# Second head's scores behind the filler and the first turn in two attentions

## The chip, the cores and the metric

One core of one Trainium2 chip runs the whole kernel. The metric is the device time of one execution in microseconds; the kernel before took 1680.92 us, the median of three runs (1678.32 to 1681.75).

## The reference, cut to what matters

```python
def attend(q, k, v, mask=None, sink=None):
    s = jnp.einsum('bqhgd,bkhd->bhgqk', q, k).astype(jnp.float32) * (HEAD_DIM ** -0.5)
    if mask is not None:
        s = jnp.where(mask, s, NEG)
    m = jnp.max(s, axis=-1, keepdims=True)
    if sink is not None:
        sk = sink.astype(jnp.float32)[None, :, :, None, None]
        m = jnp.maximum(m, sk)
    e = jnp.exp(s - m)
    den = jnp.sum(e, axis=-1, keepdims=True)
    if sink is not None:
        den = den + jnp.exp(sk - m)
    p = (e / den).astype(v.dtype)
    return jnp.einsum('bhgqk,bkhd->bqhgd', p, v)
```

Two layers: the even one has windowed attention with a sink (8 heads, 2 key heads; 512 latent and 256 context tokens), the odd one global attention (16 heads, 4 key heads; 512 queries against 768 keys). Each layer ends in a gated convolutional feed-forward part.

## The kernel before

A group of an attention is four query heads that share one key head, for one tile of 128 queries. Its work is written down as tokens: S0 to S3 are a head's scores on TensorE and their maximum on VectorE, E the exponential on ScalarE, D the denominator on VectorE and the normalization on GpSimd, C the turn (transposition) of one key tile of the *previous* group's four heads, with its split into a high and a low part on ScalarE and VectorE, and F a slot for a filler. Behind each turn follows the product with the values of the turn two before it, and behind a group's last product its output (O). Each engine takes the tokens in the order of the list. A filler is a piece of work for TensorE that is independent of the group: conditioning products (A) or pieces of the output projection (W); in the first attention nearly every slot is filled, in the second about half, from the middle of the sixth group on. There are two score buffers, so S of head h waits for the exponential of head h-2; the first turn waits for the normalization of the previous group's fourth head; a turn waits for the low part of the turn two before. The first attention has 12 groups of 2, 4 or 5 key tiles, the second 16 groups of 6.

Of the kernel before, what the change touches and what calls it, by code (L numbers as in the profile page):

```python
# [71 lines left out]
def attention_groups(l):  # L72
# [5 lines left out]
    for n in range(LAT_T):  # L78
# [2 lines left out]
    return out + [(j, n, ctx, {}) for n in ctx for j in range(B_KV)]  # L81


INTERLEAVE = ("S0 S1 F E0 D0 C S2 E1 C F D1 C C E2 S3 F D2 C E3 D3 F C".split(),
              "S0 S1 F E0 D0 C C S2 F E1 D1 C C E2 S3 F D2 C C E3 D3".split())


OUT_DONE = (4, 3)
# [15 lines left out]
def fill_steps(l):  # L104

    if l == 0:
        at, slot = fill_ada()
        at.setdefault(3, []).append(("H", 0, 0))  # L110
        at.setdefault(7, []).append(("H", 1, 0))
        at[slot - 8].append(("H", 2, 0))
        at[slot - 6].append(("H", 3, 0))
        for n in range(OUT_DONE[0]):
            for u in range(4):
                at.setdefault(slot + 5 * n + u, []).append(("W", n, (2 * u, 2 * u + 1)))
            at.setdefault(slot + 5 * n + 4, []).append(("Y", n, 0))
        return at
    at = {3 * u + 1: [("H", u, 0)] for u in range(4)}
    for n in range(OUT_DONE[1]):  # L120
        first = 3 * (C_KV * n + 5) + 2
        for k in range(KC):
            at.setdefault(first + k, []).append(("W", n, (k,)))
        at.setdefault(first + KC + 1, []).append(("Y", n, 0))
    return at
# [6 lines left out]
def attention_steps(groups, order, fill):  # L132

    steps, turned = [], []
    slots = order.count("C")
    filled = 0

    def product():  # L140

        g, i = turned.pop(0)
        steps.append(("V", g, i))
        if i == len(groups[g][2]) - 1:
            steps.append(("O", g, 0))

    for g in range(len(groups) + 1):
        n = len(groups[g - 1][2]) if g else 0
        at = {c * slots // n: c for c in range(n)}
        slot = 0  # L150
        for token in order:
            if token == "C":
                if slot in at:
                    steps.append(("T", g - 1, at[slot]))
                    turned.append((g - 1, at[slot]))
                    if len(turned) > BEHIND:
                        product()
                slot += 1
            elif token == "F":
                steps += fill.get(filled, [])  # L160
                filled += 1
            elif g < len(groups):
                steps.append((token[0], g, int(token[1])))
    assert filled > max(fill)
    while turned:
        product()
    return steps
# [16 lines left out]
def hybrid_backbone_kernel(nc, x_in, c, ctx_in, c_ctx, ada_w, ada_b, mix_pre_g, mix_post_g, ffn_pre_g,  # L184
# [4 lines left out]
    with es:  # L189
# [1021 lines left out]
        def attn_setup(l):  # L1211
            groups = attention_groups(l)
            first = [0]
            for g in groups:
                first.append(first[-1] + len(g[2]))
            return groups, attention_steps(groups, INTERLEAVE[l], fill_steps(l)), first

# [894 lines left out]
```

## Time and profile before

| | |
|---|---|
| time, median of 3 runs | 1680.92 us |
| the profiled execution's own time | 1683.92 us |
| its span in the profile | 1682.1 us |
| PE busy | 1528.1 us (91%) |
| DVE busy | 972.9 us (58%) |
| ACT busy | 723.8 us (43%) |
| POOL busy | 616.6 us (37%) |
| first scores to last scores, first attention | 168.9 to about 304 us |
| first scores to last scores, second attention | 1085.8 to about 1256 us |
| mean granted TensorE clock | 0.966 of full speed |

PE is TensorE, DVE VectorE, ACT ScalarE, POOL GpSimd. From 1108 to 1160 us, inside the second attention, PE was busy 46.05 of 52 us, DVE 42.59, ACT 40.49 and POOL 31.07, at a granted clock of 1.00. Line 1335 is the scores, 1349 the turn, 1360 and 1362 the products with the values, 1389 the exponential, 1400 and 1451 the high and low part of the turned probabilities, 1445 the maximum in the second attention, 1459 the output on DVE, 1496 the normalization.

### The profile page before, as it was taken

What the parts mean: (1) busy time and instruction counts of PE and PEld (TensorE: products, weight loads), DVE (VectorE), ACT (ScalarE), POOL (GpSimd) and SP (SyncE); (2) the same over time, 40 slices, a digit from 0 to 9 for tenths busy, and PEclk for the clock granted to TensorE, in tenths of its full rate; (3) what the DMA queues carried; (4) which work ended last, traced back from release to release, by engine and by line L of the source; (5) the groups of instructions that cost most, each with busy time, mean ns of one, the idle gap of its engine ahead of it and who ended that gap; (6) DMA issues with size and microseconds to landing.
All of it is one profiled execution on the core that took longest, in us unless ns stands there. A gap on an engine that the chain in (4) does not pass through costs nothing.

```text
span 1682.1 us, 22280 instructions
## 1 busy us (share of the span) xinstructions
PE 1528.1 (91%) x7584; PEld 1221.8 (73%) x7584; DVE 972.9 (58%) x1457; ACT 723.8 (43%) x1234; POOL 616.6 (37%) x537
## 2 busy tenths in 40 slices
PE   6988788889999999999999687789988899999998
PEld 1777456677888888887888466567776688887886
DVE  2457577458668766633344656578775544444355
ACT  3432466534323333223353633277773544443453
POOL 1351344242222222222333625264541444443444
PEclk9999899899999999999999898899999899999999
DMA  9130850104355434401112212010001233332222
GB/s 337 34 94 1 281 170 2 50 15 140 117 155 175 128 106 129 123 32 51 65 63 70 63 38 63 14 50 1 1 1 51 73 91 99 100 96 67 80 95 100
DMA packets 129136, 143.86 MB, mean 86 GB/s; under 512 B 7160, under 2 KB 95484, under 8 KB 129064
## 3 DMA queue, kind: packets, MB, share of 16 engines
q1 hardware_dynamic: 129064, 142.91, 26.9%
q8 instruction: 44, 0.72, 0.2%
q14 instruction: 28, 0.23, 0.0%
HBM read 140.79 MB, written 2.10 MB: 85 GB/s over the span
## 4 chain that ended last, share of the span: by engine, by line
PE 76%; DVE 10%; ACT 5%; POOL 4%; issue 3%; DMA 2%; SPq 0%; POOLq 0%; DVEq 0%; ACTq 0%
PE ps L461 21%; PE ps L462 21%; PE ps L463 21%; PE ps L1349 3%; PE ps L1335 2%; PE ps L1360 2%; DVE hT_lo L780 2%; ACT pT_hi L1400 1%; DVE hT_hi L778 1%; ACT prob L1389 1%; PE ps L1362 1%; DMA start_w<-in_ada_w_dram 1%; DVE o_tmp L1459 1%; PE ps L665 1%; POOL w_lo L453 1%
## 5 line engine op out<-in xcount | busy, mean ns | idle before, releaser
L453 POOL TENSOR_TENSOR w_lo<-raw,w_hi 128x1024 fp32r<-128x1024 f32 (+1 forms) x192 | 368.5, 1921 | 650.4 <-ACT w_hi L446 650.4
L461 PE MATMUL ps<-hT_hi,w_hi 128*128 128x512 f32 (+1 forms) x1072 | 383.3, 358 | 5.9 <-DVE hT_lo L780 5.0
L462 PE MATMUL ps<-hT_lo,w_hi 128*128 128x512 f32 (+1 forms) x1072 | 380.9, 355 | 0.0
L463 PE MATMUL ps<-hT_hi,w_lo 128*128 128x512 f32 (+1 forms) x1072 | 378.4, 353 | 0.0
L446 ACT ACTIVATE w_hi<-raw 128x1024 fp32r<-128x1024 f32 (+1 forms) x200 | 172.6, 865 | 183.5 <-PE ps L463 161.2
L461 PEld LDWEIGHTS ps<-hT_hi,w_hi 128*128 128x128 f32 x1072 | 202.5, 189 | 45.4 <-DVE hT_lo L780 8.6
L463 PEld LDWEIGHTS ps<-hT_hi,w_lo 128*128 128x128 f32 x1072 | 201.8, 188 | 29.8
L462 PEld LDWEIGHTS ps<-hT_lo,w_hi 128*128 128x128 f32 x1072 | 202.5, 189 | 27.7
L1961 DVE TENSOR_TENSOR g_lo<-act_g,g_hi 128x768 fp32r<-128x768 f32 (+1 forms) x84 | 106.7, 1277 | 165.5 <-ACT g_hi L1911 164.2
L461 PE MATMUL ps<-w_hi,g_hi 128*128 128x512 f32 x420 | 166.3, 396 | 3.5 <-DVE g_lo L1961 3.0
L463 PE MATMUL ps<-w_hi,g_lo 128*128 128x512 f32 x420 | 163.7, 390 | 0.0
L462 PE MATMUL ps<-w_lo,g_hi 128*128 128x512 f32 x420 | 163.7, 390 | 0.0
L1496 POOL TENSOR_SCALAR prob<-prob,small 128x768 f32<-128x768 f32 (+3 forms) x112 | 89.4, 801 | 140.8 <-DVE small L1424 140.8
L1451 DVE TENSOR_TENSOR pT_lo<-ps,pT_hi 128x512 fp32r<-128x512 f32 x140 | 95.9, 689 | 52.2 <-ACT pT_hi L1400 51.2
L461 PE MATMUL ps<-w_hi,hT_hi 128*128 128x512 f32 (+1 forms) x288 | 112.7, 391 | 7.9 <-DVE hT_lo L780 4.1
L1816 DVE SCALAR_TENSOR_TENSOR conv_b<-ps,convw,conv_b 128x511 f32<-128x511 f32 (+1 forms) x63 | 39.7, 658 | 127.1 <-ACT conv_b L1766 126.8
L1389 ACT ACTIVATE prob<-ps,small 128x768 f32<-128x768 f32 (+3 forms) x112 | 88.7, 792 | 51.9 <-DVE small L1441 33.4
L462 PE MATMUL ps<-w_lo,hT_hi 128*128 128x512 f32 (+1 forms) x288 | 108.2, 376 | 0.0
L463 PE MATMUL ps<-w_hi,hT_lo 128*128 128x512 f32 (+1 forms) x288 | 108.2, 376 | 0.0
L594 DVE SCALAR_TENSOR_TENSOR ada_acc_up<-ada_w_up,cstat,ada_acc_up 128x1024 f32<-128x1024 f32 x84 | 107.2, 1317 | 0.8
L1400 ACT ACTIVATE pT_hi<-ps 128x512 fp32r<-128x512 f32 x140 | 82.7, 597 | 54.5 <-PE ps L1349 52.6
L1766 ACT ACTIVATE conv_a<-ps,convb,convw 128x768 f32<-128x768 f32 (+1 forms) x42 | 37.2, 886 | 157.1 <-PE ps L463 156.9
(230 smaller groups left out, 2512.4 us busy)
## 6 DMA issues: line engine op xcount, KB each, us to landing
raw<-in_ffn_w_up_dram SPq DMA_DIRECT2D x84, 512.0 KB, 3.9
ada_w_up<-in_ada_w_dram SPq DMA_DIRECT2D x48, 512.0 KB, 4.1
raw<-in_ffn_w_down_dram SPq DMA_DIRECT2D x84, 256.0 KB, 2.6
ada_w<-in_ada_w_dram SPq DMA_DIRECT2D x32, 512.0 KB, 5.2
start_w<-in_ada_w_dram SPq DMA_DIRECT2D x8, 1024.0 KB, 10.8
raw<-in_c_w_qkv_dram SPq DMA_DIRECT2D x12, 512.0 KB, 3.6
raw<-in_ab_w_in_dram SPq DMA_DIRECT2D x8, 512.0 KB, 4.0
raw<-in_ab_w_out_dram SPq DMA_DIRECT2D x8, 512.0 KB, 3.8
```

Of the source, the lines that this page charges most:

```text
L446: nc.scalar.activation(w_hi[:, unit_slot(phase, m), 0:width], raw[:, n % RAW, 0:width], ACT.Copy).then_inc(hi_split, 1)
L453: by.tensor_tensor(w_lo[:, slot, 0:width], raw[:, n % RAW, 0:width], w_hi[:, slot, 0:width].bitcast(F32), ALU.subtract).then_inc(lo_split, 1)
L461: nc.tensor.matmul(outp, s_hi, m_hi, start=first, stop=False, skip_group_check=True)
L462: nc.tensor.matmul(outp, s_hi, m_lo, start=False, stop=False, skip_group_check=True)
L463: return nc.tensor.matmul(outp, s_lo, m_hi, start=False, stop=last, skip_group_check=True)
L594: op = nc.vector.scalar_tensor_tensor(out=acc[:, v, :], in0=w, scalar=f, in1=acc[:, v, :], op0=ALU.mult, op1=ALU.add)
L1349: mm = nc.tensor.transpose(bank(4 + cg % 2)[:, h * P:(h + 1) * P], probs(l)[:, g % 2, h, i * P:(i + 1) * P], ident[:, :])
L1389: nc.scalar.activation(probs(l)[:, g % 2, i, 0:W], scores(l, h, W), ACT.Exp, bias=negm[:, h:h + 1], scale=SCALE if l == 0 else 1.0, accum_ ...
L1400: nc.scalar.activation(pT_hi[:, cg % PT, :], bank(4 + cg % 2), ACT.Copy).then_inc(s(f"pT_hi{l}"), 1)
L1451: nc.vector.tensor_tensor(pT_lo[:, cg % PT, :], bank(4 + cg % 2), pT_hi[:, cg % PT, :].bitcast(F32), ALU.subtract).then_inc(s(f"pT_lo{l}"), 1)
L1496: nc.gpsimd.tensor_scalar(pr, pr, rden[:, h:h + 1], 1.0, ALU.mult, ALU.mult).then_inc(s(f"prob_norm{l}"), 1)
L1961: nc.vector.tensor_tensor(g_lo[:, m, 0:T], act_g[:, bass.ds(i * 3 + m, 1), 0:T].rearrange("p a n -> p (a n)"), g_hi[:, m, 0:T].bitcast(F32 ...
```

## The change

In both lists the second head's scores S1 stand behind the first F and the first C. In the list of the first attention the second F moves from between the second C and the third C to between S1's E0 D0 and the second C, and S3 stands before E2; in that of the second attention the second F stands behind E1 D1, and S3 before E2.

```diff
-INTERLEAVE = ("S0 S1 F E0 D0 C S2 E1 C F D1 C C E2 S3 F D2 C E3 D3 F C".split(),
-              "S0 S1 F E0 D0 C C S2 F E1 D1 C C E2 S3 F D2 C C E3 D3".split())
+INTERLEAVE = ("S0 F C S1 E0 D0 F C S2 E1 D1 C C S3 E2 F D2 C E3 D3 F C".split(),
+              "S0 F C S1 E0 D0 C S2 E1 D1 F C C S3 E2 F D2 C C E3 D3".split())
```

## Rows read from the trace of the kernel before

**Rows 1.** Timeline, second attention: start us, us, engine, line, operation [idle before, releaser].

```profile
1104.94 0.85 PE L1335 MATMUL ps<-kT,qT 128*128 128x512 f32 x4
...
1106.20 0.97 PE L1335 MATMUL ps<-kT,qT 128*128 128x512 f32 x4 [0.41 <-ACT prob L1389]
...
1106.44 0.91 POOL L1496 TENSOR_SCALAR prob<-prob,small 128x768 f32<-128x768 f32 x1 [0.95 <-DVE small L1424]
...
1107.41 0.66 PE L1349 MATMUL ps<-ident,prob 128*128 128x128 f32 x4 [0.23 <-POOL prob L1496]
...
1113.87 0.63 PE L1349 MATMUL ps<-ident,prob 128*128 128x128 f32 x4 [0.32 <-DVE pT_lo L1451]
```

**Rows 2.** Page, costliest groups: busy us, mean ns of one, idle before.

```profile
L461 PE MATMUL ps<-hT_hi,w_hi 128*128 128x512 f32 (+1 forms) x1072 | 383.3, 358 | 5.9 <-DVE hT_lo L780 5.0
```

**Rows 3.** Timeline of TensorE, first attention, a group with fillers.

```profile
232.81 0.92 PE L1335 MATMUL ps<-k0T,q0T 128*128 128x256 f32 x6 [0.23 <-ACT prob L1389]
...
233.78 1.06 PE L1252 MATMUL ps<-ada_w,cstat 128*32 128x512 f32 x8
```

## The prediction

> TensorE bounds the attentions only loosely: it is busy for most of a group, and the rest is waits at the head of the group and on the chain through ScalarE, VectorE and GpSimd. The change acts on the head. No work is added or removed; the second head's scores move behind the first turn, and one filler moves ahead of that turn.
>
> In the second attention the first scores run from 1104.94 for 0.85 us. TensorE then waits 0.41 us for the previous group's last exponential, issues the second scores, waits 0.23 us more, and starts the turn at 1107.41, released by GpSimd's normalization of 0.91 us that began at 1106.44 [rows 1]. None of this chain depends on the second scores, so without a filler the turn can't start earlier. The second scores (0.97 us at most) no longer hide in the wait and come after it: up to 0.9 us lost in a group. A filler of three matmuls at 0.36 us or less [rows 2] takes part of the hole, which leaves a loss of 0.1 to 0.5 us. VectorE's maximum over the second scores is late too. Some of the delay is absorbed, since later in the group the turn waits 0.32 us for VectorE anyway [rows 1]. I count 0.35 us over 16 groups, 5.6 us.
>
> In the first attention the filler lasts 1.06 us and covers both the 0.23 us wait for the exponential and most of the normalization [rows 3]; the head is about even. Over 12 groups I count -1 to +2 us. Without gain there the sum is 1680.9 + 5.6, say 1686 us.
>
> The strongest way to the other side: the matrix engine's wait for the exponential vanishes under the filler in both attentions, and the slack of VectorE absorbs the later second scores. At 0.23 us in 12 groups and 0.1 to 0.4 us in the 8 filled groups of the second attention, less what the others lose, that gives about 1677 us.
>
> I predict 1685.5 us, range 1678 to 1693. Chance of faster by over 0.2% 0.18, within 0.2% 0.27, slower 0.55.

## The result, and the profile after

The kernel with the change took 1700.08 us (median of 4 runs, 1699.02 to 1702.38) against 1681.34 us before on the same chips. The ratio is 1.0121, with a 95% interval from 1.0106 to 1.0135: slower by about 1.2%, some 19 us where 4.6 us were forecast, and outside the range of 1678 to 1693 us.

The page after: the span, the busy times, and the group that answers to [rows 2].

```profile
span 1697.1 us, 22280 instructions
...
PE 1525.1 (90%) x7584; PEld 1224.6 (72%) x7584; DVE 969.2 (57%) x1457; ACT 724.7 (43%) x1234; POOL 615.8 (36%) x537
...
L461 PE MATMUL ps<-hT_hi,w_hi 128*128 128x512 f32 (+1 forms) x1072 | 383.7, 358 | 7.0 <-DVE hT_lo L780 6.1
```

The instructions are as many as before. TensorE is busy 3.0 us less (1528.1 us before), and no engine is busy more than 2.8 us longer (PEld, TensorE's weight loads), so the 15.0 us between the two spans (1682.1 and 1697.1) are time in which TensorE waits. Nearly all of it lies in the second attention. From the start of its first scores to the start of its last product with the values it lasts from 1085.76 to 1270.14 before (184.4 us) and from 1087.22 to 1285.09 after (197.9 us): 13.5 us more. The other 1.5 us are there when it begins.

Timeline after, second attention, the rows that answer to [rows 1] (start us, us, engine, line, operation, idle before and its releaser):

```profile
1109.10 0.87 PE L1335 MATMUL ps<-kT,qT 128*128 128x512 f32 x4
...
1110.61 0.91 POOL L1496 TENSOR_SCALAR prob<-prob,small 128x768 f32<-128x768 f32 x1 [0.62 <-DVE small L1424]
...
1111.57 0.65 PE L1349 MATMUL ps<-ident,prob 128*128 128x128 f32 x4 [1.59 <-POOL prob L1496]
...
1112.51 0.87 PE L1335 MATMUL ps<-kT,qT 128*128 128x512 f32 x4
...
1113.22 0.60 PE L1349 MATMUL ps<-ident,prob 128*128 128x128 f32 x4
...
1118.60 0.63 PE L1349 MATMUL ps<-ident,prob 128*128 128x128 f32 x4 [0.19 <-DVE pT_lo L1451]
```

Count from the group's first scores. The first turn starts 2.47 us behind them, as it did before (1104.94 to 1107.41 in [rows 1]). But it now ends one wait of 1.59 us, where two waits of 0.41 and 0.23 us stood around the second scores. These scores run behind the turn, so the second turn comes 1.65 us after the first (1111.57 to 1113.22) and not 0.96 us (1107.41 to 1108.37 before):

```profile
1108.37 0.60 PE L1349 MATMUL ps<-ident,prob 128*128 128x128 f32 x4
```

TensorE's waits in the second attention (window 1084 to 1290; who waited for whom: us in total, times, longest), before:

```profile
PE ps L1335 <- ACT prob L1389: 9.7, 18, 2.3
...
PE ps L1349 <- POOL prob L1496: 3.5, 8, 1.6
```

and after:

```profile
PE ps L1349 <- POOL prob L1496: 22.5, 16, 2.5
...
PE ps L1335 <- ACT prob L1389: 3.1, 2, 2.3
```

19.0 us more at the first turn, 6.6 us less at the scores: 12.4 us more of waits, next to a growth of 13.5 us.

The longest of these waits, 2.49 us, is at the start of the attention. After, GpSimd's weight split (L429) stands one head later in the first group than before:

```profile
1096.07 2.36 POOL L429 TENSOR_TENSOR hT_hi<-raw,hT_hi 128x1024 fp32r<-128x1024 f32 x1
...
1098.41 1.78 POOL L1496 TENSOR_SCALAR prob<-prob,small 128x768 f32<-128x768 f32 x2
...
1100.25 1.12 PE L1349 MATMUL ps<-ident,prob 128*128 128x128 f32 x4 [2.49 <-POOL prob L1496]
```

The two normalizations begin as the split ends, and the second of them releases the turn. Before, the same split began at 1092.13, between the normalizations of the first and the second head.

A group with three fillers, before:

```profile
1147.81 0.87 PE L1335 MATMUL ps<-kT,qT 128*128 128x512 f32 x4
1149.07 0.97 PE L1335 MATMUL ps<-kT,qT 128*128 128x512 f32 x4 [0.40 <-ACT prob L1389]
1149.88 0.40 PE L461 MATMUL ps<-hT_hi 128*128 128x512 f32 x1
...
1150.59 0.60 PE L1349 MATMUL ps<-ident,prob 128*128 128x128 f32 x4
...
1151.49 0.60 PE L1349 MATMUL ps<-ident,prob 128*128 128x128 f32 x4
...
1159.01 0.39 PE L1335 MATMUL ps<-kT,qT 128*128 128x512 f32 x1
```

and after:

```profile
1156.14 0.86 PE L1335 MATMUL ps<-kT,qT 128*128 128x512 f32 x4
1156.83 0.40 PE L461 MATMUL ps<-hT_hi 128*128 128x512 f32 x1
...
1158.61 0.66 PE L1349 MATMUL ps<-ident,prob 128*128 128x128 f32 x4 [0.92 <-POOL prob L1496]
...
1159.56 0.87 PE L1335 MATMUL ps<-kT,qT 128*128 128x512 f32 x4
1160.27 0.60 PE L1349 MATMUL ps<-ident,prob 128*128 128x128 f32 x4
...
1167.77 0.39 PE L1335 MATMUL ps<-kT,qT 128*128 128x512 f32 x1
```

The turn comes 0.31 us sooner behind the first scores (2.47 us, not 2.78), since the filler now sits in the hole; the second turn comes 0.76 us later behind the first (1.66, not 0.90). The group goes from 11.20 to 11.63 us.

The granted clock also falls twice inside the second attention after. Stretches in us from the span's start, then busy us of PE, PEld, DVE, ACT, POOL, and the granted clock:

```profile
1120.00:1123.00 3.00, 1.29 (x8) 0.84 (x6) 2.29 (x4) 1.48 (x3) 3.00 (x3) 1.00 0.14 38
1123.00:1126.00 3.00, 2.88 (x12) 2.49 (x13) 0.82 (x2) 1.48 (x3) 0.06 (x1) 0.62 0.40 145
...
1236.00:1240.00 4.00, 1.82 (x12) 1.38 (x11) 2.64 (x6) 2.59 (x7) 1.81 (x2) 0.97 0.00 0
1240.00:1243.00 3.00, 3.00 (x11) 2.61 (x12) 0.69 (x1) 1.48 (x3) 0.00 (x0) 0.50 0.00 0
```

Before, the granted clock is 1.00 from 1103 to 1262 us. Both kernels begin this attention at 0.50; the clock rises to 1.00 at about 1098.5 us before, 12.7 us behind the first scores, and at about 1103.1 us after, 15.9 us behind them.

In the first attention a group of five key tiles. Before:

```profile
219.65 0.80 PE L1335 MATMUL ps<-k0T,q0T 128*128 128x256 f32 x6
...
222.79 0.65 PE L1349 MATMUL ps<-ident,prob 128*128 128x128 f32 x4
...
231.64 0.81 PE L1335 MATMUL ps<-k0T,q0T 128*128 128x256 f32 x6
```

and after, answering to [rows 3]:

```profile
217.29 0.81 PE L1335 MATMUL ps<-k0T,q0T 128*128 128x256 f32 x6
...
218.16 1.06 PE L1252 MATMUL ps<-ada_w,cstat 128*32 128x512 f32 x8
219.93 0.66 PE L1349 MATMUL ps<-ident,prob 128*128 128x128 f32 x4 [0.71 <-POOL prob L1496]
...
220.89 0.80 PE L1335 MATMUL ps<-k0T,q0T 128*128 128x256 f32 x6
```

The second scores (220.89) no longer wait, but the turn waits 0.71 us for the normalization, which it did not do before (222.79). This group goes from 11.99 us (219.65 to 231.64 before) to 12.64 us (217.29 to 229.93).

### The profile page after: what moved, and what is told of

It is laid out like the page before. It is cut to its first block, busy times and chain, and to the rows that moved or that the text cites. A ratio compares the mean times of both kernels' runs of the same rounds, so it can differ in the third digit from the quotient of the medians.

```text
span 1697.1 us, 22280 instructions
## 1 busy us (share of the span) xinstructions
PE 1525.1 (90%) x7584; PEld 1224.6 (72%) x7584; DVE 969.2 (57%) x1457; ACT 724.7 (43%) x1234; POOL 615.8 (36%) x537
## 4 chain that ended last, share of the span: by engine, by line
PE 74%; DVE 10%; ACT 5%; POOL 5%; issue 3%; DMA 2%; SPq 0%; POOLq 0%; DVEq 0%; ACTq 0%
PE ps L461 21%; PE ps L462 21%; PE ps L463 20%; PE ps L1349 3%; PE ps L1335 2%; POOL prob L1496 1%; ACT pT_hi L1400 1%; ACT prob L1389 1%; PE ps L1360 1%; DVE hT_lo L780 1%; DVE hT_hi L778 1%; DMA start_w<-in_ada_w_dram 1%; PE ps L1362 1%; DVE o_tmp L1459 1%; PE ps L665 1%
## 5 line engine op out<-in xcount | busy, mean ns | idle before, releaser
L1349 PE MATMUL ps<-ident,prob 128*128 128x128 f32 x560 | 88.1, 281 | 28.3 <-POOL prob L1496 27.0
L1349 PEld LDWEIGHTS ps<-ident,prob 128*128 128x128 f32 x560 | 66.8, 143 | 59.4 <-POOL prob L1496 42.0
## 6 DMA issues: line engine op xcount, KB each, us to landing
start_w<-in_ada_w_dram SPq DMA_DIRECT2D x8, 1024.0 KB, 10.2
```

Of the source, the lines that this page charges most:

```text
L1349: mm = nc.tensor.transpose(bank(4 + cg % 2)[:, h * P:(h + 1) * P], probs(l)[:, g % 2, h, i * P:(i + 1) * P], ident[:, :])
```

## The experiments

Each kernel was timed beside the kernel before; the first four ran on one chip, the last two on another. The diffs show only the lists. A ratio stands with its 95% interval. "Length" is the time from the start of the second attention's first scores to the start of its last product in the profile: 184.4 us before, 197.9 us with the change.

It helps to write a list down for one engine. On TensorE the second attention's list reads S0 S1 F C C S2 F C C S3 F C C before and S0 F C S1 C S2 F C C S3 F C C after, so S1 is all that moved there. E0 D0 moved behind the first turn on ScalarE and VectorE. The second F moved only against E1 D1, which matters where it carries a weight split on ScalarE and GpSimd, in the first four groups. The swap of S3 and E2 changes no engine's order, as the two run on different engines.

### The new list in the second attention only

```diff
+INTERLEAVE = ("S0 S1 F E0 D0 C S2 E1 C F D1 C C E2 S3 F D2 C E3 D3 F C".split(),
+              "S0 F C S1 E0 D0 C S2 E1 D1 F C C S3 E2 F D2 C C E3 D3".split())
```

> The new list in the second attention alone, the old one in the first. If nearly all of the loss lies in the second attention, as the profile after has it (its first scores start 1.5 us later, its last ones 15 us later), this kernel takes 1695 to 1699 us, some 13 to 17 us over the kernel before, whatever the cause inside the list. If the two attentions share the loss by their share of groups (12 and 16), it takes about 1691 us.

1695.29 us against 1682.04, ratio 1.0080 (1.0063 to 1.0097); length 197.9 us, 13.5 more than before. Most of the loss is the second attention's: 13.3 us by the medians.

### The new list in the first attention only

```diff
+INTERLEAVE = ("S0 F C S1 E0 D0 F C S2 E1 D1 C C S3 E2 F D2 C E3 D3 F C".split(),
+              "S0 S1 F E0 D0 C C S2 F E1 D1 C C E2 S3 F D2 C C E3 D3".split())
```

> The new list in the first attention alone. The profile after has the start of the second attention 1.5 us later, so 1682 to 1685 us if the first attention costs only that; about 1690 us if the losses are shared by groups.

1685.41 us against 1682.04, ratio 1.0020 (1.0009 to 1.0032). The first attention costs 3.4 us by the medians, a little over what was expected; the sum of the two, 16.6 us, is near the whole.

### S1 back ahead of the first turn

```diff
-"S0 F C S1 E0 D0 F C ...", "S0 F C S1 E0 D0 C ..."
+"S0 F S1 C E0 D0 F C ...", "S0 F S1 C E0 D0 C ..."
```

> The new lists, but with S1 put back ahead of the first turn (S0 F S1 C): the first filler still leads it, and the second filler stays where the change put it. Theory A (the second scores behind the first turn are the loss: that turn is released by GpSimd's normalization at a fixed time after the last exponential, and 0.7 us of scores no longer fit in front of it): the kernel comes back to 1677 to 1684 us. Theory B (the loss comes from the second filler's new place, which in the first groups also puts a 2.4 us weight split on GpSimd one head later): it stays at 1695 us or more.

1692.73 us against 1682.04, ratio 1.0067 (1.0050 to 1.0084); length 192.4 us. (The diff is against the kernel with the change.) Neither theory holds: the loss is 10.7 us in place of 18.7, so only 8 us or so came back, and the rows show why. Timeline of the second attention, a group with fillers, of this kernel:

```profile
1156.81 0.86 PE L1335 MATMUL ps<-kT,qT 128*128 128x512 f32 x4
...
1158.20 0.86 PE L1335 MATMUL ps<-kT,qT 128*128 128x512 f32 x4
...
1159.27 0.66 PE L1349 MATMUL ps<-ident,prob 128*128 128x128 f32 x4 [0.21 <-POOL prob L1496]
...
1160.46 0.89 ACT L1389 ACTIVATE prob<-ps,small 128x768 f32<-128x768 f32 x1
...
1161.50 0.97 PE L1335 MATMUL ps<-kT,qT 128*128 128x512 f32 x4 [0.20 <-ACT prob L1389]
```

The turn again comes 2.46 us behind the first scores. But E0 stands behind that turn's copy in the list (C E0), so the first exponential starts only at 1160.46, and the third scores, which take over its buffer, wait for it (the row at 1161.50). The change thus moves a second thing that its description does not name: the first exponential on ScalarE. The last two runs take the two apart.

### The old place of the second filler, S1 and E0 D0 behind the first turn

```diff
+INTERLEAVE = ("S0 F C S1 E0 D0 S2 E1 C F D1 C C E2 S3 F D2 C E3 D3 F C".split(),
+              "S0 F C S1 E0 D0 C S2 F E1 D1 C C E2 S3 F D2 C C E3 D3".split())
```

> The old lists with S1 alone moved behind the first F and the first C; the second filler keeps its old place. Theory A: 1694 to 1701 us, the whole loss or nearly. Theory B: 1680 to 1686 us.

S1 is not the only token that moves here: in "C S1 E0 D0" the first exponential stands behind the first turn too, as in the whole change. What this kernel leaves out is the second filler's new place. It took 1699.72 us against 1682.04, ratio 1.0103 (1.0086 to 1.0120), near the whole change (1.0121). Length 194.6 us, 10.2 more than before, and TensorE's wait at the turns from 1084 us on is

```profile
PE ps L1349 <- POOL prob L1496: 21.1, 16, 2.2
```

The rest of its loss lies in the first attention, where a group of five key tiles takes 13.06 us (223.31 to 236.37) against 12.64 with the whole change and 11.99 before. There the second filler stays between the second and third turn, and the third scores wait again (0.23 us). So the second filler's new place is no cause of the loss in the first attention; in the profile it takes some of it back. In the second attention a group with fillers takes 11.63 us in this kernel and with the whole change alike; the 3.3 us between the two lengths are the clock, which drops here once and there twice, and the first two groups, where the first turn waits 1.37 us here (at 1106.53) and 2.49 there.

### Only E0 D0 behind the first turn, second attention

```diff
-"S0 S1 F E0 D0 C C S2 F E1 D1 C C E2 S3 F D2 C C E3 D3"
+"S0 S1 F C E0 D0 C S2 F E1 D1 C C E2 S3 F D2 C C E3 D3"
```

> The kernel before, with only E0 D0 of the second attention's list moved behind the first turn (S0 S1 F C E0 D0 C S2); S1 and all fillers keep their old places, the first attention is untouched. Theory A (the scores S1 behind the turn are the loss) leaves this kernel at 1681 to 1684 us. Theory C (the change also puts the first exponential behind the first turn's copy on ScalarE, so the third scores, which need its buffer, are held back) gives 1687 to 1692 us, the 8 us that the profile of the run with S1 put back shows in the second attention.

1687.03 us against 1680.00, ratio 1.0040 (1.0025 to 1.0055); length 191.9 us, 7.5 more. A group with fillers of this kernel:

```profile
1149.22 0.86 PE L1335 MATMUL ps<-kT,qT 128*128 128x512 f32 x4
...
1150.55 1.92 DVE L1445 TENSOR_REDUCE small<-ps 128x1 f32<-128x768 f32 x2
...
1152.63 0.60 ACT L1400 ACTIVATE pT_hi<-ps 128x512 fp32r<-128x512 f32 x1 [2.20 <-PE ps L1349]
...
1153.13 0.90 ACT L1389 ACTIVATE prob<-ps,small 128x768 f32<-128x768 f32 x1
...
1154.16 0.97 PE L1335 MATMUL ps<-kT,qT 128*128 128x512 f32 x4 [0.20 <-ACT prob L1389]
```

The exponential starts at 1153.13, and the third scores come 4.94 us behind the first; in the kernel before the exponential started at 1150.11, 2.30 us behind the first scores, and the third scores came 4.58 us behind them (1147.81 to 1152.39). The Trainium skill, "TensorE: Matmul & The Clock Gate", section "Architectural detail: the array is 16× 32×32, not 1× 128×128", says that ScalarE and VectorE take their instructions strictly first in, first out. The trace agrees: two maxima ran from 1150.55 for 1.92 us, so the one that E0 needs had ended by about 1151.5, and yet ScalarE stood idle for 2.20 us until the copy of the turn at 1152.63, which comes first in its list.

### S1 behind the turn, E0 D0 ahead of it, second attention

```diff
-"S0 S1 F E0 D0 C C S2 F E1 D1 C C E2 S3 F D2 C C E3 D3"
+"S0 F E0 D0 C S1 C S2 F E1 D1 C C E2 S3 F D2 C C E3 D3"
```

> The second attention's list of the kernel before, with S1 behind the first F and the first turn, but E0 D0 kept ahead of that turn (S0 F E0 D0 C S1 C S2); the first attention is untouched. Theory A: the loss of the run with S1 alone moved, about 10 us in the second attention by its profile, stays: 1690 to 1695 us. Theory C: it goes, 1681 to 1685 us. If either move alone is enough to fill the slack, both kernels of this call are slow.

1690.79 us against 1680.00, ratio 1.0062 (1.0040 to 1.0084); length 196.4 us, 12.0 more, with two clock drops. A group with fillers:

```profile
1148.95 0.86 PE L1335 MATMUL ps<-kT,qT 128*128 128x512 f32 x4
...
1151.42 0.66 PE L1349 MATMUL ps<-ident,prob 128*128 128x128 f32 x4 [0.92 <-POOL prob L1496]
...
1152.37 0.87 PE L1335 MATMUL ps<-kT,qT 128*128 128x512 f32 x4
1153.08 0.60 PE L1349 MATMUL ps<-ident,prob 128*128 128x128 f32 x4
...
1160.59 0.40 PE L1335 MATMUL ps<-kT,qT 128*128 128x512 f32 x1
```

11.64 us a group, the same as with the whole change (11.63), though the exponential is early. So in a group with fillers the place of S1 alone gives the whole loss, and once S1 is behind the turn, E0 adds nothing: the third scores then stand behind the second ones, which gives the exponential its time. The place of E0 costs only where S1 is ahead.

## Why the kernel got slower, and what the prediction got right and wrong

Some words first. A group of the attention takes four heads. Their scores are S0 to S3 on TensorE, their exponentials E0 to E3 on ScalarE. A turn (C) is TensorE's transposition of one key tile of the previous group's probabilities, and a filler (F) is independent work for TensorE, which only about half of the places in the second attention have.

The main cause: the second head's scores used to fill the time in which the first turn must wait. That turn is released by GpSimd's normalization of the previous group's last head, and its time does not depend on the second scores: in the second attention, in a group without a filler at its head, it starts 2.47 us after the group's first scores both before and after. Behind it the scores cost TensorE their full 0.7 us, and the hole in front of it stays open. TensorE's waits for that normalization in the second attention rose from 3.5 to 22.5 us, its waits for exponentials at the scores fell from 9.7 to 3.1 us, and the attention took 197.9 us in place of 184.4. A kernel with S1 behind the filler and the turn in the second attention, all else of its list kept in order, took 1690.8 us against 1680.0 us, an interval of 0.4% to 0.8% slower. In the 14 groups after the first two, and without what the clock took, its profile shows 7.9 us of loss in all, the same as that of the whole change.

Point by point:

- *The side and the chain.* The forecast was slower, by the second attention, because the turn cannot start earlier and the second scores lose their cover. That held: the turn's delay behind the first scores is 2.47 us before and after where no filler stands ahead of it, and the new list in the second attention alone cost 13.3 us (1695.3 against 1682.0 us).
- *The size, the step that failed.* The prediction priced a group of the second attention at 0.35 us, from "up to 0.9" without filler and "0.1 to 0.5" with one, less a part that later waits would absorb: 5.6 us over 16 groups. The attention grew by 13.5 us. The price was too low: the 14 groups after the first two lost 7.9 us without the clock's part, 0.56 us each and not 0.35. With a filler at its head a group lost 0.42 to 0.49 us (11.20 to 11.63 in one), the top of the stated band: the filler brought the turn 0.31 us earlier, the scores put 0.76 us behind it, and next to nothing was absorbed. Without one a group went from 10.74 to 11.33 us and another from 10.96 to 11.69: 0.59 and 0.73 us. The wait of 0.32 us for VectorE that was to absorb the delay only shrank to 0.19. The rest of the 13.5 us is 2.9 us of clock, for which the sum had no term, and 2.7 us in the first two groups. The sum is also 1686.5 us, which was told as 1686 and forecast as 1685.5.
- *The clock, missing in the sum.* Before, the granted clock was 1.00 through these groups. After, it fell twice from 1.00 to 0.50, that is from 2.4 to 1.2 GHz, behind stretches in front of a turn in which TensorE had been busy only 1.29 of 3 us and 1.82 of 4 us. The two groups hit took 12.86 and 13.22 us where a kernel with the change but the second filler in its old place, and no drop at those places, has 11.53 and 11.68: 2.9 us together. The Trainium skill, "TensorE: Matmul & The Clock Gate", section "What's actually happening", says that "the default state is throttled, and activity releases the throttle"; that agrees with drops that appear only where the wait at the turn has grown. The profiles of the three other kernels that have S1 behind the turn in the second attention show one or two such drops each behind its first groups, those of the two that have S1 ahead of it none. That the longer wait is what brings a drop is read from this pattern and not tested; a wait of 2.18 us in the same profile brought none.
- *The first exponential, put at nothing.* The new list also puts the first exponential, E0, behind the first turn. Moved alone in the second attention it cost about 7 us (1687.0 against 1680.0 us), because ScalarE copies the turn before it starts the exponential, and the third scores wait for that buffer. With S1 behind the turn it is hidden: a group with fillers takes 11.64 us with E0 early and 11.63 with E0 late. With S1 put back ahead of the turn and E0 left late the kernel still took 1692.7 us against 1682.0. The two losses do not add, as each uses up the same slack.
- *The first attention.* -1 to +2 us were counted, with the filler covering the wait for the exponential and most of the normalization, and 0 went into the sum. The new list there alone took 1685.4 us against 1682.0, 3.4 us or 0.1% to 0.3% slower, so this term was too low as well. The wait for the exponential at the second scores did vanish under the filler, as said; but the turn then waits 0.71 us for the normalization, and the 1.06 us filler does not cover both. A group of five key tiles went from 11.99 to 12.64 us.
- *The other side* (waits vanish under the filler, slack absorbs the rest) did not come. The waits at the scores vanished, 6.6 us of them in the second attention, and 19.0 us came back at the turn.

What makes up the 13.5 us, from the profile: 2.9 us the clock in two groups; 7.9 us the other loss in the 14 groups from the third on (164.8 us against 154.1 from the first turn of the third group to the first turn behind the last group's scores, less the clock); 2.7 us in the first two groups. There the first turn waits 2.49 us: a weight split of 2.36 us on GpSimd (the low part of a weight of the output projection) now stands one head later, and the normalization that releases the turn runs behind it. The clock also stayed at 0.50 until 15.9 us behind the first scores, against 12.7 us before. A kernel that leaves the second filler, and with it the split, in its old place, all else of the change kept, waits there 1.37 us and not 2.49, and its first two groups lose 1.6 us and not 2.7. So about 1.1 us is the split's place, by one profile of each; in the medians it does not show (1699.7 us for that kernel, 1700.1 with the whole change, two separate comparisons). It was not tested by a run that a shorter normalization would give the time back; that the turn is released by it is read from the trace. The medians differ by 18.7 us and the two profiled executions by 15.1 (1699.02 and 1683.92 us), so about 4 us of the measured difference are not in the two traces.

## What to carry to other kernels

When an engine waits for a result whose time is fixed by a chain elsewhere, count what work stands in front of the wait, not only where waits are named: work moved from in front of it to behind it is no longer free; here 0.7 us of scores cost a group 0.4 to 0.8 us. A token that moves in an interleaving list moves on every engine that reads the list, so go through the diff engine by engine. A longer single wait of TensorE can cost more than its length when the clock falls with it, as in two groups here.

## What the runs showed of the hardware that was not expected

Idle times of TensorE of 1.83 and 2.17 us in front of a turn, in a stretch where TensorE was otherwise busy, were followed at once by a granted clock of 0.50. Four score matmuls then took 1.48 us (1124.35) against 0.87 at full clock, and the group took 1.3 to 1.5 us longer. An idle time of 2.18 us (in front of the turn at 1193.41) left the clock at 1.00, and kernels that differ only in order had zero, one or two such drops.
